# Order of VectorE's and ScalarE's work in the last attention steps and in the last feed-forward block of a hybrid decoder layer

## The chip, the cores and the metric

One Trainium2 chip, all 8 cores, one launch. Each core computes 128 of the 1,024 output rows; there is no exchange between cores. The metric is the device time of the slowest core in microseconds, the median of several runs.

## What is computed

A decoder layer on x (1 x 1024 x 1024, float32), conditioned by a vector c:

```
mod = c @ w_mod + b_mod          -> sh1, sc1, g1, sh2, sc2, g2
h = RMSNorm(x) * (1 + sc1) + sh1
u = h @ w_in, split among three mixers:
  conv: GLU -> causal depthwise conv, 31 taps -> LayerNorm -> silu -> W (512 x 1024)
  nsa : 8 heads, 2 key/value heads; compressed, selected and windowed attention, gated -> W
  lru : conv, 4 taps -> gated linear recurrence, times gelu(gate) -> W
merged = sum_b sigmoid(h @ W_merge_b + b_b) * y_b
x1 = x + g1 * (merged @ W_out)
h2 = RMSNorm(x1) * (1 + sc2) + sh2
x2 = x1 + g2 * ((silu(h2 @ Wa) * (h2 @ Wb)) @ W_ffn_out)        FFN width 2816
out = RMSNorm(x2)
```

## The kernel before

The program is written by hand: one instruction stream for each engine, joined by semaphores, each stream executed in its order. All weights flow from HBM as units of 512 KB through a ring of slots; SP issues all loads in one order, `UNITS`, and ahead of each load waits until the slot's earlier content was used.

**Attention steps.** A loop over `u` = 0 to 7 (`NST` = 8) stands in the stream of each engine. Steps with even `u` treat the selected keys of a pair of heads, odd ones the window and the compressed keys. TensorE does the scores of step `u + 1`, the transposes of the exponentials (`turn_p`) and their products with the values (`values`). Into each step it fits *fill* jobs (`FILL`, L444) that have nothing to do with attention: merge gates in steps 0 to 5, and in steps 6 and 7 the products of two branches with their output weights: `lru` half 0 and half 1 in step 6, `conv` half 0 and half 1 in step 7. Each is 8 matmuls of 128x128 by 512 at L1112. All fill jobs write the same PSUM bank, bank 7 (`PS[:, 7, :]`). So TensorE waits ahead of each (`fill_used`) until VectorE has read the former job out of the bank: `used(job)`, which for an output calls `add_branch` (L1701 for the first branch, L1705 and L1708 for the others). `conv` half 0 also needs `ln_silu` (L1748), which VectorE does at the start of step 7.

**Modulation rows.** VectorE also computes `c @ w_mod` for the later modulations: `mod_row` (L1546) is a dot product over a 128x1024 tile in one instruction (L1368), 24 of them out of three buffers `MP`, spread over the steps by `MOD_ROWS` (L453): three in step 6 (rows 19, 20, 21, counted from 0), two in step 7 (22, 23). SP loads each row (L491) once the row three before it was read. `ROWS_LATE` (L455) says how many of a step's rows stand behind `used(FILL[u][0])` and, in odd steps, `outputs(u)`; the others stand ahead of both. The last row of a vector is followed by `spread_diagonal` (L1564), and TensorE's `spread` (L1229) after step 7 needs it.

```python
                weights(u)
                rows_first = len(MOD_STEP[u]) - ROWS_LATE[u]
                for v, k in MOD_STEP[u][:rows_first]:
                    mod_row(v, k)
                used(FILL[u][0])
                ...
                if u % 2:
                    outputs(u)
                for v, k in MOD_STEP[u][rows_first:]:
                    mod_row(v, k)
                for job in FILL[u][1:]:
                    used(job)
```

**Feed-forward.** 11 blocks (`NF`) of 256 columns. TensorE's order is: in(i), transposes(i - 1), out(i - 2). in(i) is 24 matmuls (L1095), the transposes of the product are two (L1320), out(i) is 12 (L1333). Weights are split into a high and a low half: ScalarE copies the high one (`hi`, L395), VectorE subtracts it (`low`, L401), and both halves go through TensorE. Between these, in each block ScalarE does `silu(i)` (L864) and `f_high(i)` (FH, L870, the high half of the transposed product), and VectorE `product(i)` (FT, L1798) and `f_low(i)` (FL, L1802). The units of output weights are `fo{i}0` and `fo{i}1`. After the last block VectorE adds the result to x1 (L1823, L1824), and the final norm follows.

Of the kernel before, what the change touches and what calls it, by code (L numbers as in the profile page):

```python
# [48 lines left out]
NF = FFN // FB  # L49
# [98 lines left out]
def build(nc):  # L148
# [18 lines left out]
    with ctx:  # L167
# [117 lines left out]
        def col(name, i=0, n=1):  # L285
            a = COL[name][0] + i
            return COLS[:, a:a + n]
# [103 lines left out]
        def make_hi(act, name):  # L391

            wait_raw(act, name)
            slot_free(act, name, HI_BEFORE)
            act.activation(high_half(name), raw(name), ACT.Copy).then_inc(s["w_hi"], 1)  # L395
# [56 lines left out]

        MOD_ROWS = [2, 3, 3, 3, 4, 4, 3, 2]  # L453

        ROWS_LATE = [1, 1, 1, 1, 2, 2, 1, 1]  # L455
        MOD_STEP = [[divmod(KT + sum(MOD_ROWS[:u]) + i, KT) for i in range(n)] for u, n in enumerate(MOD_ROWS)]


# [133 lines left out]
        def _(act):  # L592
            hi = lambda name: make_hi(act, name)
# [266 lines left out]
            def silu(i):  # L860
                act.wait_ge(*unit_used(f"fi{i}3"))
                if i >= 2:
                    act.wait_ge(s["f_prod"], i - 1)
                act.activation(SA[:, i % 2, :], PS[:, i % 2, 0:FB], ACT.Silu).then_inc(s["f_silu"], 1)  # L864

            def f_high(i):
                act.wait_ge(s["ft_mm"], i + 1)
                if i >= 2:
                    act.wait_ge(*unit_used(f"fo{i - 2}1"))
                act.activation(FH[:, i % 2].rearrange("p a b -> p (a b)"), PS[:, 2 + i % 2, 0:FB], ACT.Copy).then_inc(s["f_hi"], 1)  # L870

            later = [name for name in UNITS[AT["fi13"] + 1:]]
            for i in range(NF):
                silu(i)
                for name in later[6 * i:6 * i + 3]:
                    hi(name)
                f_high(i)
                for name in later[6 * i + 3:6 * i + 6]:
                    hi(name)
            assert 6 * NF >= len(later)  # L880
            act.activation(SQ2[:, 1:2], col("valid"), ACT.Sqrt)
            for h in range(2):
                act.wait_ge(s["fin_ready"], h + 1)
# [464 lines left out]
        def _(dve):  # L1348
# [325 lines left out]
            def weights(u):  # L1674

                j, odd = divmod(u, 2)
                c = slice(1, 3) if odd else slice(0, 1)
                dve.wait_ge(s["att_ex"], EX[u])
                att.link(dve.reciprocal(RR[:, :, c], DEN[:, :, c]))
                gates = GT[:].rearrange("p (g j n) -> p g j n", g=2, j=GROUP)[:, :, j, c]  # L1680
                att.link(dve.tensor_tensor(RR[:, :, c], RR[:, :, c], gates, ALU.mult))
                if odd:
                    dve.tensor_tensor(RR[:, :, 2], RR[:, :, 2], ROWOK.to_broadcast([P, 2]), ALU.mult).then_inc(s["att_fr"], 1)
# [55 lines left out]
            for u in range(NST):  # L1739
# [17 lines left out]
# [3 lines that stand above are left out]
# [34 lines left out]
            def product(i):  # L1794
                dve.wait_ge(s["f_silu"], i + 1)
                if i >= 2:
                    dve.wait_ge(s["ft_mm"], i - 1)
                dve.tensor_tensor(FT[:, i % 2, :], SA[:, i % 2, :], PS[:, i % 2, FB:2 * FB], ALU.mult).then_inc(s["f_prod"], 1)  # L1798

            def f_low(i):  # L1800
                dve.wait_ge(s["f_hi"], i + 1)
                dve.tensor_tensor(FL[:, i % 2].rearrange("p a b -> p (a b)"), PS[:, 2 + i % 2, 0:FB],  # L1802
                                  FH[:, i % 2].rearrange("p a b -> p (a b)").bitcast(F32), ALU.subtract).then_inc(s["f_lo"], 1)
# [1 line left out]
            for k in QK:  # L1805
                low(f"fi1{k}")
            for i in range(NF):
                product(i)
                if i + 2 < NF:
                    for k in range(3):  # L1810
                        low(f"fi{i + 2}{k}")
                f_low(i)
                if i + 2 < NF:
                    low(f"fi{i + 2}3")
                low(f"fo{i}0")
                low(f"fo{i}1")
# [125 lines left out]
```

## Time and profile before

| | us |
|---|---|
| median of 3 runs | 451.13 |
| lowest | 451.04 |
| profiled execution, device time | 452.44 |
| its span (core 5, the slowest) | 450.5 |
| spans of the 8 cores | 442.0 to 450.5 |
| busy in the span: TensorE / VectorE / ScalarE | 419.3 / 343.5 / 230.1 |
| moved | 107.12 MB, mean 238 GB/s |

The span runs from a core's first to its last instruction; the device time adds what lies around it. Attention steps 6 and 7 lie at about 280 to 310 us, the feed-forward from about 341 us to the end. In a timeline each line has the start, the duration, engine, source line and operation, what it writes and reads, and in brackets how long its engine was idle before it and what ended that.

### The profile page before, as it was taken

To read this page: it belongs to the slowest core of one execution; us is meant where nothing else is said; L and a number is where in the kernel's file an instruction comes from. 1 tells how busy PE (TensorE), PEld (TensorE's weight loads), DVE (VectorE), ACT (ScalarE), POOL (GpSimd) and SP (SyncE) were. 2 spreads that over 40 slices of the span, in tenths; PEclk is the share of its full clock that TensorE was granted. 3 is DMA by queue.
4 is the path that set the end of the run, shared out by engine and by line. 5 is a ranking of instruction groups with operands and counts; after the bars stand their busy time and mean duration, and the time that the engine had idled before them with its cause. 6 is when DMAs were issued, how large, how long until landed. Compare 5 with 4: busy or idle time off the path is not lost.

```text
span 450.5 us, 5808 instructions; the slowest of 8 cores (442.0 to 450.5 us)
## 1 busy us (share of the span) xinstructions
PE 419.3 (93%) x2123; PEld 306.6 (68%) x2123; DVE 343.5 (76%) x611; ACT 230.1 (51%) x322; POOL 6.7 (1%) x26
## 2 busy tenths in 40 slices
PE   7799999999999999989999999699968999999973
PEld 5577889999998886545554555344427888888752
DVE  2798777999988559999869568635275799878864
ACT  3565043464087965444243335413158787677761
POOL 5000000000000000000000000000000000000000
PEclk9899999999999999989999999889995999999987
DMA  6998388133310999962999998994594999999941
GB/s 196 327 322 278 109 239 299 47 84 117 124 73 8 297 319 345 318 217 62 268 280 347 244 316 304 290 322 183 152 392 124 307 320 341 335 317 315 356 168 47
DMA packets 30270, 107.12 MB, mean 238 GB/s; under 512 B 3361, under 2 KB 4257, under 8 KB 30242
## 3 DMA queue, kind: packets, MB, share of 16 engines
q1 hardware_dynamic: 30242, 106.76, 72.8%
q8 instruction: 17, 0.28, 0.3%
q14 instruction: 11, 0.09, 0.1%
HBM read 106.22 MB, written 0.52 MB: 237 GB/s over the span
## 4 chain that ended last, share of the span: by engine, by line
PE 65%; DVE 14%; DMA 14%; ACT 3%; issue 3%; DVEq 0%; SPq 0%; ACTq 0%
PE PS L1112 14%; PE PS L978 13%; PE PS L1095 12%; PE PS L1333 6%; DMA WM<-mod 5%; DMA MP<-mod_rest 4%; DVE CACC L1543 4%; PE PS L897 4%; PE PS L1000 3%; DMA RAWU<-units 3%; PE PS L1179 2%; PE PS L1035 2%; PE PS L1165 2%; DVE WM L1368 2%; PE PS L1012 2%
## 5 line engine op out<-in xcount | busy, mean ns | idle before, releaser
L401 DVE TENSOR_TENSOR LOU<-RAWU,HIU 128x1024 fp32r<-128x1024 f32 x37 | 44.5, 1220 | 4.3 <-ACT HIU L395 4.0
L1368 DVE CUSTOM_DVE_ANT_0 MP<-MP,CROW,COLS 128x1024 f32<-128x1024 f32 x24 | 30.5, 1281 | 15.5 <-DMA MP<-mod_rest 15.4
L395 ACT ACTIVATE HIU<-RAWU 128x1024 fp32r<-128x1024 f32 x37 | 38.1, 1053 | 6.4 <-DMA RAWU<-units 6.2
L785 ACT ACTIVATE PT<-PS 128x512 f32<-128x512 f32 x28 | 15.7, 591 | 45.9 <-PE PS L1165 45.9
L1112 PE MATMUL PS<-RAWU,OWNH 128*128 128x512 f32 x72 | 35.6, 618 | 0.0
L1543 DVE SCALAR_TENSOR_TENSOR CACC<-CVI,COLS,CACC 128x128 f32<-128x128 f32 x120 | 32.3, 346 | 0.0
L897 PE MATMUL PS<-HH,HIU 128*128 128x512 f32 x64 | 26.3, 412 | 3.6 <-DVE HL L1405 3.6
L897 PE MATMUL PS<-HL,HIU 128*128 128x512 f32 x64 | 26.0, 406 | 0.0
L897 PE MATMUL PS<-HH,LOU 128*128 128x512 f32 x64 | 25.9, 405 | 0.0
L401 DVE TENSOR_TENSOR LOX<-RAWX,HIU 128x1024 fp32r<-128x1024 f32 x15 | 18.3, 1223 | 8.5 <-ACT HIU L395 8.2
L978 PE MATMUL PS<-HH,HIU 128*128 128x342 f32 (+1 forms) x128 | 23.9, 329 | 0.0
L401 DVE TENSOR_TENSOR LOU<-RAWU,HIX 128x1024 fp32r<-128x1024 f32 x18 | 21.6, 1220 | 2.9 <-ACT HIX L395 2.8
L1095 PE MATMUL PS<-HIU,H2H 128*128 128x512 f32 x52 | 21.8, 419 | 1.0 <-issue 1.0
L978 PE MATMUL PS<-HH,LOU 128*128 128x342 f32 (+1 forms) x128 | 22.5, 318 | 0.0
L978 PE MATMUL PS<-HL,HIU 128*128 128x342 f32 (+1 forms) x128 | 22.5, 318 | 0.0
L1095 PE MATMUL PS<-LOU,H2H 128*128 128x512 f32 x56 | 22.1, 394 | 0.0
L978 PEld LDWEIGHTS PS<-HH,HIU 128*128 128x128 f32 x128 | 20.3, 189 | 2.2 <-issue 2.2
L1095 PE MATMUL PS<-HIU,H2L 128*128 128x512 f32 x52 | 21.6, 415 | 0.0
L1368 DVE CUSTOM_DVE_ANT_0 WM<-WM,CROW,COLS 128x1024 f32<-128x1024 f32 x16 | 20.2, 1277 | 1.8 <-DMA WM<-mod 1.5
L1179 PEld LDWEIGHTS PS<-PT,V 128*64 128x64 f32 x208 | 10.9, 136 | 15.6 <-issue 12.6
L395 ACT ACTIVATE HIX<-RAWU 128x1024 fp32r<-128x1024 f32 x18 | 18.6, 1057 | 3.9 <-DMA RAWU<-units 3.9
L978 PEld LDWEIGHTS PS<-HH,LOU 128*128 128x128 f32 x128 | 20.5, 189 | 0.0
(307 smaller groups left out, 935.2 us busy)
## 6 DMA issues: line engine op xcount, KB each, us to landing
RAWU<-units SPq DMA_DIRECT2D x89, 512.0 KB, 10.9
MP<-mod_rest SPq DMA_DIRECT2D x24, 512.0 KB, 9.7
RAWX<-units SPq DMA_DIRECT2D x21, 512.0 KB, 9.7
WM<-mod SPq DMA_DIRECT2D x16, 512.0 KB, 9.6
RAWE<-units SPq DMA_DIRECT2D x16, 512.0 KB, 13.9
XT<-x_turned SPq DMA_DIRECT2D x8, 512.0 KB, 15.6
RAWU<-mod_rest SPq DMA_DIRECT2D x8, 512.0 KB, 7.3
RAWA<-units SPq DMA_DIRECT2D x8, 512.0 KB, 10.8
```

Of the source, the lines that this page charges most:

```text
L395: act.activation(high_half(name), raw(name), ACT.Copy).then_inc(s["w_hi"], 1)
L401: dve.tensor_tensor(low_half(name), raw(name), high_half(name).bitcast(F32), ALU.subtract).then_inc(s["w_lo"], 1)
L785: act.activation(PT[:, q % 2].rearrange("p a b -> p (a b)"), PS[:, 4 + TI[u, k] % 2, :], ACT.Copy).then_inc(s["att_ev"], 1)
L897: ins = pe.matmul(PS[:, 2 * c + b, :], w[:, k % 4, cs], h[:, k, b * HW:(b + 1) * HW], start=(k == 0 and i == 0), stop=(k == KT - 1 and i = ...
L978: last = pe.matmul(out, w[:, k, :], h[:, k, a:a + n], start=(i == 0), stop=(i == 3 * KT - 1))
L1000: last = pe.matmul(PS[:, 6 + half, :], WAX[c][:, a, :], XR[:, c % 2, half * HW:(half + 1) * HW], start=True, stop=True)
L1095: last = pe.matmul(out, h[:, k, :], w[:, i, cols], start=(n == 0), stop=(n == len(terms) - 1))
L1112: last = pe.matmul(out, h[:, k, :], w[:, i, :], start=(k == 0), stop=(k == nk - 1))
L1179: last = pe.matmul(PS[ds, 6, br * P:(br + 1) * P], v, PT[0:m, QI[u, k] % 2, 2 * i + g, :], start=(n == 0 or tiles[n - 1][0] != br), stop=( ...
L1333: last = pe.matmul(PS[:, 6 + h, :], y[:, i % 2, f, :], w[:, 0, h * HW:(h + 1) * HW], start=(i == 0 and f == 0 and n == 0), stop=(i == NF - ...
L1368: return dve.tensor_tensor_reduce(w, w, CROW[:], 1.0, bias, ALU.mult, ALU.add, out)
L1543: ins = dve.scalar_tensor_tensor(CACC[:, c, :], src, w, CACC[:, c, :], ALU.mult, ALU.add)
```

## The change

Two edits. The first changes two entries of `ROWS_LATE`: in step 6 all three modulation rows stand behind `used(lru half 0)`, in step 7 both stand behind `used(conv half 0)` and `outputs`. The second reorders ScalarE and VectorE in the last two feed-forward blocks: ScalarE does `silu(10)` after the first of the four last output-weight copies (`fo90`, `fo91`, `fo100`, `fo101`), ahead of `f_high(9)`, and `f_high(10)` ahead of the last copy; VectorE does `product(10)` right behind `product(9)`. TensorE's and SP's streams are as before.

```diff
-        ROWS_LATE = [1, 1, 1, 1, 2, 2, 1, 1]
+        ROWS_LATE = [1, 1, 1, 1, 2, 2, 3, 2]
...
-            for i in range(NF):
+            for i in range(NF - 2):
                 silu(i)
                 for name in later[6 * i:6 * i + 3]:
                     hi(name)
                 f_high(i)
                 for name in later[6 * i + 3:6 * i + 6]:
                     hi(name)
-            assert 6 * NF >= len(later)
+            last = later[6 * (NF - 2):]
+            assert len(last) == 4
+            silu(NF - 2)
+            hi(last[0])
+            silu(NF - 1)
+            f_high(NF - 2)
+            hi(last[1])
+            hi(last[2])
+            f_high(NF - 1)
+            hi(last[3])
...
             for i in range(NF):
-                product(i)
+                if i < NF - 1:
+                    product(i)
+                if i == NF - 2:
+                    product(NF - 1)
                 if i + 2 < NF:
```

## Rows read from the trace of the kernel before

**Rows 1.** Spans and mean granted TensorE clock of the cores

```profile
core 3: 450.1 us, clock 0.977
core 5: 450.5 us, clock 0.965
core 7: 449.7 us, clock 0.976
```

**Rows 2.** Timeline of VectorE, core 5, steps 6 and 7: start, duration, instruction, idle before

```profile
284.95 1.28 DVE L1368 CUSTOM_DVE_ANT_0 MP<-MP,CROW,COLS 128x1024 f32<-128x1024 f32 x1
...
287.84 1.28 DVE L1368 CUSTOM_DVE_ANT_0 MP<-MP,CROW,COLS 128x1024 f32<-128x1024 f32 x1 [1.59 <-DMA MP<-mod_rest]
...
291.66 1.28 DVE L1368 CUSTOM_DVE_ANT_0 MP<-MP,CROW,COLS 128x1024 f32<-128x1024 f32 x1 [1.93 <-DMA MP<-mod_rest]
...
296.51 0.69 DVE L1701 SCALAR_TENSOR_TENSOR MERGED<-GM,PS 128x512 f32<-128x512 f32 x1 [3.56 <-PE PS L1112]
297.35 0.69 DVE L1748 SCALAR_TENSOR_TENSOR CACC<-CSQ,CACC 128x512 f32<-128x512 f32 x1
...
298.44 1.28 DVE L1368 CUSTOM_DVE_ANT_0 MP<-MP,CROW,COLS 128x1024 f32<-128x1024 f32 x1
```

**Rows 3.** Timeline of TensorE, core 5, steps 6 and 7

```profile
280.77 3.70 PE L1112 MATMUL PS<-RAWB,HS 128*128 128x512 f32 x8
...
285.86 1.14 PE L1179 MATMUL PS<-PT,V 128*64 128x128 f32 x16 [0.96 <-ACT PT L785]
289.85 6.63 PE L1112 MATMUL PS<-RAWA,HS 128*128 128x512 f32 x8 [2.85 <-DVEq L1703]
...
299.42 3.70 PE L1112 MATMUL PS<-RAWU,CACC 128*128 128x512 f32 x8
```

**Rows 4.** Windows, core 5: us, busy (count) of five engines, clock, DMA share, GB/s

```profile
290.00:297.00 7.00, 7.00 (x15) 3.19 (x16) 1.78 (x3) 0.00 (x0) 0.00 (x0) 0.59 0.99 303
407.00:415.60 8.60, 8.60 (x40) 6.96 (x39) 6.92 (x7) 5.96 (x8) 0.00 (x0) 1.00 1.01 313
...
436.00:439.00 3.00, 3.00 (x8) 2.42 (x9) 1.90 (x3) 1.87 (x3) 0.00 (x0) 0.50 0.02 5
```

**Rows 5.** Timelines of TensorE and VectorE, core 3, step 6 and start of 7

```profile
287.29 1.14 PE L1179 MATMUL PS<-PT,V 128*64 128x128 f32 x16 [0.97 <-ACT PT L785]
289.59 5.22 PE L1112 MATMUL PS<-RAWA,HS 128*128 128x512 f32 x8 [1.16 <-DVEq L1703]
...
297.76 3.70 PE L1112 MATMUL PS<-RAWU,CACC 128*128 128x512 f32 x8
...
291.58 1.28 DVE L1368 CUSTOM_DVE_ANT_0 MP<-MP,CROW,COLS 128x1024 f32<-128x1024 f32 x1 [2.10 <-DMA MP<-mod_rest]
```

**Rows 6.** Waits of SP's queue, core 5, 280 to 451: total us, times, longest

```profile
SPq L480 <- PE PS L1095: 50.6, 39, 9.2
```

**Rows 7.** Timeline of ScalarE, core 5, last block

```profile
431.51 1.06 ACT L395 ACTIVATE HIU<-RAWU 128x1024 fp32r<-128x1024 f32 x1 [0.18 <-DMA RAWU<-units]
432.48 0.37 ACT L870 ACTIVATE FH<-PS 128x256 fp32r<-128x256 f32 x1
```

**Rows 8.** Timeline of VectorE, core 5, last block

```profile
432.88 0.42 DVE L1802 TENSOR_TENSOR FL<-PS,FH 128x256 fp32r<-128x256 f32 x1 [2.49 <-ACT FH L870]
433.22 2.35 DVE L401 TENSOR_TENSOR LOU<-RAWU,HIU 128x1024 fp32r<-128x1024 f32 x2
435.49 0.41 DVE L1798 TENSOR_TENSOR FT<-SA,PS 128x256 f32<-128x256 f32 x1
...
442.13 0.69 DVE L1823 TENSOR_TENSOR OUTR<-PS,G2B 128x512 f32<-128x512 f32 x1 [2.34 <-PE PS L1333]
```

**Rows 9.** Timeline of TensorE, core 5, transposes of block 10

```profile
435.96 0.69 PE L1320 MATMUL PS<-IDENT,FT 128*128 128x128 f32 x2 [2.29 <-DVE FT L1798]
```

**Rows 10.** Timeline of TensorE, core 3, transposes of block 10

```profile
435.48 0.44 PE L1320 MATMUL PS<-IDENT,FT 128*128 128x128 f32 x2 [3.92 <-DVE FT L1798]
```

## The prediction

> **What bounds the kernel now.** I read four views in this order. The spans of the cores come first: core 5 ends last, with cores 3 and 7 less than 1 us behind it [rows 1], so a gain has to appear in all three. The chain of waits of core 5 then shows which stage leans on what; the timelines of VectorE and TensorE over the two last attention steps, and of ScalarE, VectorE and TensorE over the last block, show the waits themselves; the windows give clock and transfer share.
>
> Step 6 of attention. VectorE finishes the factors of step 6 at about 284.9 us and reads a modulation row at 284.95. The next row hasn't landed; it starts at 287.84 after 1.59 us of idle time [rows 2]. Only behind it does VectorE read bank 7 (the 8 products of `lru` half 0), although TensorE had written that bank at 280.77 + 3.70 = 284.47 [rows 3]. TensorE may not overwrite the bank before that. It has nothing else from 285.86 + 1.14 = 287.0 until 289.85, and then its 8 products take 6.63 us where the same 8 took 3.70 [rows 3]: over 290 to 297 us the granted clock is 0.59, so most of that stretch is at 1.2 GHz and not 2.4 [rows 4]. TensorE had been mostly idle just before. Core 3 shows the same with other numbers: products may start at 287.29 + 1.14 = 288.4, start at 289.59 and take 5.22 [rows 5].
>
> The feed-forward blocks. TensorE is busy all the time (8.60 of 8.60 us, clock 1.00), with the transfers also at full share (1.01, 313 GB/s) [rows 4]. Loads wait for slots that TensorE frees, the longest wait being 9.2 us [rows 6].
>
> The last block. ScalarE copies the high halves of output weights in order and stands waiting for their transfers: the third of four starts at 431.51, and the FH of block 9 follows only at 432.48 [rows 7]. VectorE, in order too, waits 2.49 us for that FH, then does it, two low halves, and only then the product of block 10 at 435.49 [rows 8]. TensorE finished its preceding work at about 433.5 and stands still until that product arrives (2.29 us of idle before 435.96) [rows 9]; from 436 to 439 us its clock is 0.50 [rows 4]. The first final row operation starts at 442.13 [rows 8]: 6.17 us after the transposes.
>
> **Part one, ROWS_LATE from 1, 1 to 3, 2.** No instruction is added and no transfer changes its place on SP's queue. In step 6 all three rows now stand behind the reading of `lru` half 0; in step 7 both stand behind the reading of `conv` half 0 and `outputs`.
>
> Core 5, step 6. VectorE reads the bank at 284.95, done by 285.65. TensorE is then bound by its own work and starts `lru` half 1 at 287.0 rather than 289.85: 2.85 us. I take its 8 products at 3.70 us, since the halt before them is gone: 287.0 + 3.7 = 290.7, against 296.48. If the clock falls nonetheless they take up to 6.63. VectorE now has row 19 (its first of the step) at 285.65 to 286.9, row 20 at 287.84 to 289.05, and row 21, which landed at 291.66, until 292.87 [rows 2]. The reading of half 1 stands behind row 21, so it begins at 292.9, not 290.7. So 2.2 us of the gain goes to a transfer that was hidden until now. Then follow, as before, reading and silu product: 297.35 - 296.51 + 0.69 = 1.53 us [rows 2], so `conv` half 0 starts at 294.4 instead of 299.42 [rows 3]. Part one gives core 5 5.0 us.
>
> Core 3. Products of half 1 run from 288.4 to 292.1; the same turns and values follow as before (297.76 - 289.59 - 5.22 = 2.95) [rows 5], so `conv` half 0 starts at 295.05 instead of 297.76: 2.7 us. Row 21 landed there at 291.58 [rows 5], so VectorE gets the reading and silu done by 291.6 + 1.2 + 1.5 = 294.3, in time.
>
> Step 7. Row 22, at 298.44 before [rows 2], moves behind `outputs`, and one more row of 1.2 us precedes the diagonal and the reading of `conv` half 1. TensorE does 8 `conv` products and 8 spreads (3.7 + 1.8) after `conv` half 0 before it wants that diagonal; VectorE's queue (branch read, `outputs`, two rows, diagonal, 1.4 + 1.5 + 2.4 + 1.2 = 6.5) starts with the end of half 0, and TensorE reaches the diagonal 1.3 + 3.7 + 1.8 = 6.8 us after it. So 0.3 us is to spare: cost nothing; without this cover, up to 1.2 us. SP: row 22 may be loaded after row 19 was read, which is 0.7 us later; row 23 hangs on row 20, which waits for its own landing anyway. The skip loads, `wo` and block 0 of the feed-forward stand behind row 23 on SP's queue, and so don't move by this. They then wait for slots that TensorE frees, which come earlier by what TensorE gained.
>
> Does this pass through 110 us of feed-forward? Issues wait for TensorE [rows 6], so a common shift moves both. But the transfers are at full share [rows 4], and a block asks for 3 MB in about 8.6 us, some 365 GB/s, above the 313 that the window shows; the stage lives on its lead. Lower bound of what passes: nothing; upper: everything. I take nearly everything, as the stage's start is set by a slot freed by TensorE, and leave the rest to the range.
> The Trainium skill (HBM Reference, Specifications) says that the two cores of a domain share bandwidth, about 358 GB/s each with both streaming and about 425 for one alone. The 313 GB/s lies below that. By this rule a late core that draws nearer its neighbour would lose time in which it streams alone; that speaks against this change and is the mechanism of the first rival.
>
> **Part two, silu and product of block 10 ahead.** Again nothing is added: ScalarE has silu(10) behind one copy, VectorE product(10) behind product(9). TensorE does block 10's first products before block 9's transposes, so silu(10) never holds FH(9) back by more than its own 0.37 us, as every FH comes after them.
>
> Core 5. silu(10) at about 430.2, product(10) by 431.0. FH(9) by 431.25 instead of 432.85. The third copy still waits until 431.51. TensorE's transposes of block 10 come straight after block 8's output, at 433.5. VectorE: FL(9) from 431.3, two low halves to 434.05 at 1.2 each (2.35 for two [rows 8]), FL(10) behind TensorE's transposes and FH(10), 434.3 to 434.65, two more low halves to 437.05. TensorE needs the last of these at 433.85 + 2.8 + 0.7 = 437.3. So it runs through, VectorE 0.2 us ahead of it, and the first half of the output ends at about 438.1 rather than 442.1. Check from the other side: the halt saved is 2.4 us, and 3.00 us at clock 0.50 [rows 4] cost 1.5; sum 3.9. I take 4.0. What is late next is FL(10) with the low halves of fo10, on VectorE. If the clock falls anyway, 2.4 remains.
>
> Core 3 had a halt of 3.92 us at that place [rows 10], so up to 3.92 + 1.5 = 5.4; but its VectorE queue can't end so early (its copies wait for transfers longer). I take 4.6, between 4.0 and 5.4.
>
> **Sum.** Core 5: 450.5 - 5.0 - 4.0 = 441.5. Core 3: 450.1 - 2.7 - 4.6 = 442.8, which now ends last. Core 7 I put with core 3. The profiled execution had 452.44 us, 1.94 around its span: 442.8 + 1.94 = 444.7, that is 7.7 less. The median of the runs is 451.13; less 7.7 it is 443.4 us. This is 1.7% faster, just inside the 2% which is about what a measurement of this kernel can tell from no change.
>
> **Rivals.**
> 1. Transfers eat part one. For: full share throughout, 365 asked and 313 given. Against: loads wait for slots. Then only part two stays: 451.1 - 4.2 = 446.9. Chance 0.12.
> 2. Last landings eat part two: the final copies wait for transfers [rows 7]; if the last lands 3 to 4 us late relative to TensorE, its low half is late. Against: the third landed at 431.5, and the fourth followed without idle time. Only part one: 451.1 - 3.0 = 448.1. Chance 0.07.
> 3. Core 5's gain is that of all late cores, as where a row comes late differs from one execution to the next: 451.1 - 9.5 = 441.6 and below, faster than 2%. For: core 5 is the slowest and has the largest stall; cores 3 and 7 could have had it. Against: core 3's own rows give only 2.7. Chance 0.28.
> 4. Slower. A row that lands late now holds the reading of bank 7. In step 6, row 21 had reserve until 295.3 (296.5 less its 1.2 us); now each us past 289.5 costs one. Both rows of step 7 are ahead of `conv` half 1's reading. Break-even is a landing 5.0 + 4.0 = 9 us later than 291.66; 2% slower needs 18 us later, time 460. Against: rows landed within a few us of their due time. Chance 0.02.
> Forecast: 0.51.
>
> Range for 8 in 10: from 440.3 (rival 3, with 1.3 of spread) to 447.4, which takes in rival 1. Faster by over 2% means below 442.1: rival 3 and a little of the forecast's lower side, 0.30. Slower 0.02. Within 2%: 0.68.
>
> **What would show it.** Step 6: the reading of half 0 right behind the factors; 8 products of `lru` half 1 at 3.7 us; then a wait of VectorE for a row's transfer, with silu behind it. Step 7: spreads without a wait. Tail: no halt of TensorE ahead of the last transposes, clock 1.00 there, about 4.7 us from transposes to final row operation. From the end of attention to the last load the duration should be as before within 1 us. Wrong would be: a clock of 0.5 in either place; longer feed-forward blocks; another core, untouched by both, ending last.

## The result and the profile after

The changed kernel takes 447.01 us (median); the ratio to the kernel before is 0.9874, 95% interval 0.9825 to 0.9922: 1.3% faster, 5.7 us of 451. The ratio leaves out the executions of either kernel in which some cores were granted a lower clock (up to 499 us). I had forecast 443.4 us, 7.7 us less, in a range of 440.3 to 447.4. The range holds the time and the interval lies clear of 1, which my chances, most of them on "within 2%", didn't say. Both halts that the change aims at are gone; the sum was too large.

Spans and clocks of four cores of the changed kernel's profiled execution; they answer to [rows 1].

```profile
core 3: 438.3 us, clock 0.979
core 4: 447.0 us, clock 0.981
core 5: 440.4 us, clock 0.986
...
core 7: 443.3 us, clock 0.982
```

Another core ends last, by 3.7 us. The mean of the eight spans is 441.3 us; it was 447.0 before. That difference is 5.7 us too; since the eight spans scatter, each mean is known to about 1 us, so agreement to a tenth is partly luck.

**Steps 6 and 7.** VectorE of core 5 in the changed kernel (from L880 on, the line numbers of the kernel are larger by 9 or more), to be held against [rows 2].

```profile
282.82 0.69 DVE L1710 SCALAR_TENSOR_TENSOR MERGED<-GM,PS 128x512 f32<-128x512 f32 x1
...
286.95 1.28 DVE L1377 CUSTOM_DVE_ANT_0 MP<-MP,CROW,COLS 128x1024 f32<-128x1024 f32 x1 [0.76 <-DMA MP<-mod_rest]
288.54 0.69 DVE L1710 SCALAR_TENSOR_TENSOR MERGED<-GM,PS 128x512 f32<-128x512 f32 x1 [0.30 <-PE PS L1121]
289.38 0.69 DVE L1757 SCALAR_TENSOR_TENSOR CACC<-CSQ,CACC 128x512 f32<-128x512 f32 x1
```

TensorE of core 5 in the same stretch, against [rows 3].

```profile
278.63 3.70 PE L1121 MATMUL PS<-RAWB,HS 128*128 128x512 f32 x8
283.74 1.14 PE L1188 MATMUL PS<-PT,V 128*64 128x128 f32 x16 [0.97 <-ACT PT L785]
284.81 3.70 PE L1121 MATMUL PS<-RAWA,HS 128*128 128x512 f32 x8
...
291.45 3.70 PE L1121 MATMUL PS<-RAWU,CACC 128*128 128x512 f32 x8
```

`lru` half 1 follows without idle time and at full speed. From the start of `lru` half 0 to that of `conv` half 0 it is 291.45 - 278.63 = 12.8 us here and on the seven other cores; before it was 14.0 to 18.6, mean 15.2. So part one gives 2.4 us on the mean core, 5.8 on core 5 and 1.2 on the cores with the shortest stretch. VectorE still waits 0.76 us for a row, but half 1 of `lru` isn't ready then either.

Core 5 was the exception before. VectorE and then TensorE of core 0 in the kernel before:

```profile
282.20 1.28 DVE L1368 CUSTOM_DVE_ANT_0 MP<-MP,CROW,COLS 128x1024 f32<-128x1024 f32 x1
...
283.41 1.28 DVE L1368 CUSTOM_DVE_ANT_0 MP<-MP,CROW,COLS 128x1024 f32<-128x1024 f32 x1
...
284.62 0.68 DVE L1701 SCALAR_TENSOR_TENSOR MERGED<-GM,PS 128x512 f32<-128x512 f32 x1
```

```profile
285.41 3.70 PE L1112 MATMUL PS<-RAWA,HS 128*128 128x512 f32 x8 [1.16 <-DVEq L1703]
```

Both rows had landed and VectorE never stands still; TensorE waits 1.16 us because the bank is read behind two rows' own work. So it is on 39 of the 40 cores in the profiles of the kernel before and of e5, e7, e11 and e15 (below), which keep the old entry for step 6: a halt of 1.15 to 1.17 us. (In e2 and e4, which keep it too, it is 0.18 us on the cores with the lowest clock and 1.16 on the others.) Only core 5 of the kernel before waits longer, 2.85 us, for a row's transfer. What differs otherwise is the clock behind the same halt: the 8 products take 3.70 us on 26 of the 40 cores and 5.2 to 5.4 on 13. No run here shows what decides that.

**The last block.** VectorE of core 5 in the changed kernel, against [rows 8].

```profile
423.65 0.41 DVE L1807 TENSOR_TENSOR FT<-SA,PS 128x256 f32<-128x256 f32 x1
425.16 0.42 DVE L1807 TENSOR_TENSOR FT<-SA,PS 128x256 f32<-128x256 f32 x1 [1.10 <-ACT SA L864]
425.50 0.41 DVE L1811 TENSOR_TENSOR FL<-PS,FH 128x256 fp32r<-128x256 f32 x1
425.84 2.35 DVE L401 TENSOR_TENSOR LOU<-RAWU,HIU 128x1024 fp32r<-128x1024 f32 x2
...
432.04 0.69 DVE L1835 TENSOR_TENSOR OUTR<-PS,G2B 128x512 f32<-128x512 f32 x1 [1.14 <-PE PS L1342]
```

TensorE of core 5, transposes of blocks 9 and 10, against [rows 9].

```profile
424.37 0.38 PE L1329 MATMUL PS<-IDENT,FT 128*128 128x128 f32 x2
427.37 0.38 PE L1329 MATMUL PS<-IDENT,FT 128*128 128x128 f32 x2
```

The product of block 10 comes before FL(9), no idle time stands ahead of the last transposes (2.29 us before), and the first final row operation follows them after 432.04 - 427.37 = 4.7 us (6.17 before). From the end of the last input product to that operation it is 13.0 us on the mean core before and 8.7 after: 4.3 us. The feed-forward ahead of it went from 89.3 to 89.8 us in the mean of the cores, so 2.4 + 4.3 - 0.5 = 6.2. The mean core also starts `lru` half 0 0.3 us later than before and needs 0.3 us more between `conv` half 0 and the feed-forward, which leaves about the 5.7.

**The core that ends last.** TensorE and then ScalarE of core 4 in the changed kernel.

```profile
429.38 0.44 PE L1329 MATMUL PS<-IDENT,FT 128*128 128x128 f32 x2 [1.84 <-DVE FT L1807]
...
430.68 0.63 PE L1342 MATMUL PS<-HIU,FH 128*128 128x512 f32 x1
```

```profile
426.68 1.06 ACT L395 ACTIVATE HIU<-RAWU 128x1024 fp32r<-128x1024 f32 x1 [1.64 <-DMA RAWU<-units]
```

Core 4's weight unit `fo81` landed late. silu(9) and product(9) stand behind it, so TensorE halts before the transposes of block 9; the clock of 427 to 434 us is 0.76. It is the same kind of halt one block earlier, and from attention's end to its own core 4 needs 132.3 us where the seven others need 128.4 to 129.9. This makes about half of its delay: of the 5.7 us that core 4 ends behind the mean core, 2.7 were there before step 6 (it starts `lru` half 0 at 282.77 us, the mean core at 280.06).

### The profile page after: what moved, and what is told of

It reads as the page before. It is cut to its first block, busy times and chain, and to the rows that moved or that the text cites. A ratio compares the mean times of both kernels' runs of the same rounds, so it can differ in the third digit from the quotient of the medians.

```text
span 447.0 us, 5807 instructions; the slowest of 8 cores (438.3 to 447.0 us)
## 1 busy us (share of the span) xinstructions
PE 414.1 (93%) x2123; PEld 303.3 (68%) x2123; DVE 343.6 (77%) x611; ACT 230.5 (52%) x322; POOL 6.7 (2%) x26
## 4 chain that ended last, share of the span: by engine, by line
PE 65%; DVE 15%; DMA 12%; ACT 4%; issue 3%; SPq 0%; DVEq 0%; ACTq 0%
PE PS L987 13%; PE PS L1121 13%; PE PS L1104 9%; PE PS L906 9%; DMA RAWU<-units 7%; DVE CACC L1552 6%; PE PS L1342 5%; PE PS L1009 3%; DMA MP<-mod_rest 3%; DMA XT<-x_turned 2%; PE PS L1188 2%; PE PS L1044 2%; PE PS L1021 2%; PE PS L1174 1%; DVE PBS L1676 1%
## 5 line engine op out<-in xcount | busy, mean ns | idle before, releaser
L395 ACT ACTIVATE HIX<-RAWU 128x1024 fp32r<-128x1024 f32 x18 | 18.6, 1058 | 5.5 <-DMA RAWU<-units 5.4
```

## The experiments

**The parts one by one, first set.** e1 is the kernel before with `ROWS_LATE = [1, 1, 1, 1, 2, 2, 3, 2]` alone, e2 with the new order of the last block alone, e3 the changed kernel. e4 puts work into TensorE's halt:

```diff
             for i in range(NF + 2):
                 if i < NF:
                     ffn_in(i)
+                if i == NF:
+                    for _ in range(5):
+                        pe.matmul(PS[:, 4, :], ONES[:], DIAG[1][:, 0:4, :].rearrange("p a b -> p (a b)"), start=True, stop=True)
                 if 1 <= i <= NF:
                     ffn_turn(i - 1)
```

> The kernel before with only the two entries of ROWS_LATE changed. In the trace of the changed kernel, from the first product of lru half 0 to the first of conv half 0 it takes 12.8 us on every core (12.7 to 12.9), where before it took 14.0 to 18.6 (mean 15.2). Theory A (what part one gives passes through the feed-forward whole): the slowest core gains about what the late cores gained, 2.5 to 4 us, ratio about 0.993. Theory B (the transfers are the bound of the feed-forward and eat part one): under 1 us, ratio 0.998 to 1.0, and the time from the first feed-forward product to the last input product grows from 89 us to 91 or more. In both the halt ahead of the last transposes stays, at about 6 to 7 us behind the last input product.

> The kernel before with only the last block's silu, product and FH reordered. From the end of the last input product to the first final row operation: 13.1 us mean before, 8.7 in the changed kernel. Theory A: this is independent of part one, 4.4 us, ratio 0.990. Rival (the halt is only moved: with the order mended the last landings become the limit): under 2.5 us, and VectorE or ScalarE wait for transfers of fo100 or fo101 while TensorE stands still ahead of its last 12 products.

> The changed kernel itself, on the same chip as its parts. If the parts add: 2.5 to 4 us and 4.4 us, 7 to 8 us, ratio 0.983 to 0.985. If they share a limit (which core ends last is set by late transfers in the feed-forward, as on core 4 of the profiled execution of the changed kernel, 132.3 us from attention's end to its own against 128.4 to 129.9 on the seven others): 5 to 6 us, ratio 0.987 to 0.989.

> The kernel before, with five products of 128x128 by 512 into a free PSUM bank put into TensorE's stream ahead of the transposes of block 10; they take 5 x 0.43 = 2.2 us of the halt of 2.3 to 3.9 us that TensorE has there, and nothing reads them. If the halt costs its length and, on top, the lower clock after it (0.50 over 3 us on core 5): the halt stays, but the last 18 products take 4.2 to 4.7 us and not 5.4 to 6, so 1.2 to 1.5 us less in the cores that had the low clock, ratio 0.997. If the low clock there is no loss (the products wait for low halves anyway): no change.

On this chip the kernel before took 476.91 us, and parts and whole 476.84, 476.27 and 476.18; e4 took 481.14. Most cores were granted a mean clock of 0.87 to 0.95 in all of these, the kernel before among them, and the medians of parts and whole lie within 0.2% of it. The timelines do say something. `lru` half 0 to `conv` half 0 took 12.8 to 14.3 us in e1 and 14.0 to 15.8 in e2. And from last input product to first final row operation it took 9.1 to 9.2 us in e1, which still has the old order there, and 8.5 in e2. Neither theory of e2 had that: with the old order the halt is 0.38 us here, not 2.3 to 3.9. The feed-forward took 97 to 99 us, with TensorE never idle. e4 had a mistake of mine: a product of this shape is logged as two lines, so five take 4.3 us, longer than any halt.

**Three products in the halt.** As e4, with `range(3)`.

> As e4, with three products where e4 had five. I had counted one product at 0.43 us, but the spreads of the kernel, of the same shape, are logged as two lines of 0.43 each, so that five take 4.3 us, more than the halt of 2.3 to 3.9 us; three take 2.6. Clock theory: the last 18 products follow the transposes of block 10 in 4.7 us and not 6.2 (core 5 of the kernel before: 435.96 to 442.13), up to 1.5 us less on cores that had the low clock there, ratio 0.996 to 0.998. Rival (the low clock costs nothing, as the products wait for low halves): ratio 1.000 to 1.002, and TensorE idle inside the last 18 products.

Ratio 1.0082 (1.0046 to 1.0118), slower, which neither theory had as a whole. Its cores explain it. Six of the eight in the profiled execution had a mean clock of 0.941 to 0.946; such cores have next to no halt to fill (0.38 us in e1 and e10), so the three products are nearly pure cost. On such cores the mean span over all executions of e5 is 2.6 us above that of the kernel before (453.1, 450.5), on the cores at 0.965 and more it is 1.1 us below (443.7, 444.8; standard error 0.5). TensorE of core 3, one of the latter: the three added products (six lines in the log), the transposes, and then the window behind them, whose clock is the 1.00 near its end.

```profile
425.84 2.74 PE L1343 MATMUL PS<-DIAG,ONES 128*128 128x512 f32 x6
428.79 0.44 PE L1320 MATMUL PS<-IDENT,FT 128*128 128x128 f32 x2 [0.21 <-DVE FT L1801]
```

```profile
429.00:433.50 4.50, 4.50 (x22) 3.61 (x21) 2.69 (x3) 1.87 (x3) 0.00 (x0) 1.00 0.00 0
```

From these transposes to the first final row operation it takes 433.5 - 428.8 = 4.7 us, where core 3 of the kernel before took 6.3. With TensorE busy in the halt the clock behind it stays at 1.00 (2.4 GHz), which is worth 1.1 to 1.6 us though the transposes come no earlier: the clock theory holds where there is a halt.

**The parts again, beside each other.**

> Only the two entries of ROWS_LATE, as e1; on the chip of e1 the cores granted a clock of 0.8 to 0.9 in the feed-forward hid what the parts do. Now the gain is expected to depend on the clock: on every core lru half 0 to conv half 0 in 12.8 us (14.0 to 18.6 before). It passes through the feed-forward whichever limit holds there: ratio 0.993 to 0.996. Rival (transfers eat it): ratio 0.998 to 1.0 and a feed-forward longer by 1.5 us or more.

> Only the last block reordered, as e2. Clock theory: on cores with clock 1.00 in the feed-forward, from the last input product to the first final row operation 8.4 to 8.9 us (13 before), ratio 0.990 where all cores are such; on cores granted about 0.8 there TensorE is slower than the transfers, the halt isn't there even before, and the stretch takes 8.5 us where it took 9.1 with the old order (e1, e2): 0.6 us, ratio 0.998. Rival (the gain of part two is the same at any clock): 0.990 in both.

> The changed kernel beside its parts. The parts touch different stretches, so their gains add: the ratio is e6 plus e7 less 1, within 0.002. Rival (they share a limit, the core that ends last being set by late transfers): smaller than the sum by 0.003 or more.

> The changed kernel with the same idea in blocks 8 and 9: ScalarE does silu(8) and silu(9), VectorE product(8) and product(9) ahead of the copies and low halves of the output weights that come before them now. In the profiled execution of the changed kernel TensorE stood still 1.7 to 4.4 us in the feed-forward, most of it ahead of the transposes, waiting for a product that waited behind a weight unit's transfer (core 4: 428.91, behind a unit that landed at 426.68). If that is what costs: 1 to 2 us less than the changed kernel, ratio 0.982 to 0.985 where all cores have clock 1.00. If only transfers limit: as the changed kernel, the wait moving from the transposes to the output products. On cores at 0.8: as the changed kernel.

e9 does in blocks 8 and 9 what the change does in block 10 (`AHEAD` is 7):

```diff
                 f_high(i)
-                for name in later[6 * i + 3:6 * i + 6]:
+                hi(later[6 * i + 3])
+                if i >= AHEAD:
+                    silu(i + 1)
+                for name in later[6 * i + 4:6 * i + 6]:
                     hi(name)
...
+                if 7 <= i < NF - 2:
+                    product(i + 1)
                 low(f"fo{i}0")
```

Ratios: part one 0.9970 (0.9942 to 0.9998), part two 0.9978 (0.9949 to 1.0006), both 0.9949 (0.9913 to 0.9984), e9 0.9957 (0.9928 to 0.9985). 0.9970 + 0.9978 - 1 = 0.9948: the parts add. Nearly all cores of these executions had a mean clock of 0.92 to 0.94. Part two has the 0.998 that the clock theory gave for such cores. Part one lies between the two ranges of e6, though its stretch is 12.9 us as expected, against 14.5 in e7; what becomes of the gain is seen below. The rival of e7, the same 4 us at any clock, falls: the stretch at the end takes 8.5 us in e6 and 7.5 in e7.

**Both kinds of core in one execution.**

> As e6, to be read by the clock of the cores in the feed-forward. On cores with clock 1.00 there: halt before the last transposes as in the kernel before (from last input product to first final row operation 12 to 14 us), 12.8 us from lru half 0 to conv half 0. Whole time, if the slowest cores are of that kind: ratio 0.992 to 0.996. On cores at about 0.8 (feed-forward 96 us and more): 8.5 to 9.2 us for the first stretch, ratio 0.996 to 0.998 as in e6.

> As e7. On cores with clock 1.00 in the feed-forward the stretch from last input product to first final row operation is 8.4 to 8.9 us against 12 to 14 in e10 on the same chip, and the whole time has ratio 0.990 if the slowest cores are such; on cores at about 0.8: 7.5 to 8.5 against 8.5 to 9.2, ratio 0.998. Rival (the gain doesn't hang on the clock but on when transfers land): the stretch differs by 4 us on slow-clock cores as well.

> As e9. With clock 1.00 in the feed-forward, TensorE's idle time there (1.7 to 4.4 us in the changed kernel) shrinks to under 1 us if it waits for products behind transfers, and the ratio is that of the changed kernel less 0.002 to 0.004 (0.984 to 0.986). If the transfers themselves are late: the idle time stays in sum, and moves from the transposes to the input or output products; ratio 0.987.

> The changed kernel again, read by kind of core. In e10 to e12 the spans of cores with mean clock of 0.965 and more averaged 444.8 us before, 443.4 with part one, 440.0 with part two; of cores at 0.93 to 0.955 450.5, 449.1 and 449.7. If the parts add: 438.6 on the first kind (6.2 less than before) and 448.4 on the second (2.1 less). If they share a limit: 440 and more on the first kind.

The feed-forward in the executions of e10 and e13, window 355 to 415 us (columns as in [rows 4]): first core 0, then core 4 of e10, then core 4 of e13.

```profile
355.00:415.00 60.00, 60.00 (x237) 49.78 (x236) 48.53 (x53) 39.49 (x52) 0.00 (x0) 0.81 1.00 330
```

```profile
355.00:415.00 60.00, 59.70 (x267) 48.24 (x266) 53.17 (x57) 44.52 (x54) 0.00 (x0) 1.00 1.01 333
```

```profile
355.00:415.00 60.00, 60.00 (x236) 49.77 (x236) 48.56 (x52) 39.75 (x52) 0.00 (x0) 0.81 1.00 330
```

One core is granted 1.00 and logs 267 products in 60 us; another, in the same execution, 0.81 (between the two levels of 1.2 and 2.4 GHz) and 237. The transfers run at the same rate in both. A core at 0.81 has its last units in time, and what it waits for is TensorE: of ScalarE's timeline in e10, core 0 (0.81), the FH of block 9 and its idle time; then core 0 of e11, the silu of block 10.

```profile
433.04 0.38 ACT L870 ACTIVATE FH<-PS 128x256 fp32r<-128x256 f32 x1 [3.38 <-PE PS L1320]
```

```profile
433.70 0.38 ACT L864 ACTIVATE SA<-PS 128x256 f32<-128x256 f32 x1 [5.01 <-PE PS L1104]
```

And TensorE ahead of the transposes of block 10 in e10, which has the old order at the end: core 0 (0.81), then core 5 (1.00).

```profile
436.53 0.49 PE L1320 MATMUL PS<-IDENT,FT 128*128 128x128 f32 x2 [0.38 <-DVE FT L1798]
```

```profile
426.04 0.69 PE L1320 MATMUL PS<-IDENT,FT 128*128 128x128 f32 x2 [3.45 <-DVE FT L1798]
```

The halt is 0.38 us on the one and 3.45 on the other. From last input product to first final row operation the cores at 1.00 took 14.3 us in e10 and 7.6 to 8.2 in e11, those at 0.81 9.1 and 8.5. So the gain of part two hangs on the clock of the feed-forward, and the rival of e11, 4 us on either kind, falls. Then I grouped the spans of all cores in all executions of e10 to e16 (one chip) by the core's mean clock: 0.965 and more, or 0.930 to 0.955.

| kernel | 0.965 and more: mean span, cores | 0.930 to 0.955 |
|---|---|---|
| before (with e10 to e12) | 444.8, 76 | 450.5, 108 |
| before (with e13 to e16) | 444.9, 92 | 450.4, 146 |
| part one (e10) | 443.4, 28 | 449.1, 66 |
| part two (e11) | 440.0, 26 | 449.7, 18 |
| both (e13) | 438.6, 40 | 448.7, 72 |
| ahead from block 8 (e12) | 438.4, 24 | 448.5, 76 |
| ahead in all blocks (e14) | 438.6, 22 | 448.2, 56 |
| ScalarE's order only (e15) | 441.5, 48 | 450.5, 64 |
| entry of step 6 only (e16) | 443.5, 20 | 448.8, 72 |

The standard error of these means is 0.2 to 0.5 us on the left and 0.1 to 0.3 on the right. On cores at full clock the change gives 444.9 - 438.6 = 6.3 us, 1.4 by part one and 4.8 by part two; the parts add (6.2). On the others it gives 1.7, of 1.4 by part one and 0.7 by part two. The chip's whole time is that of the slowest core, and nearly every execution there had cores at 0.94; e10 has ratio 0.9974 (0.9961 to 0.9988), e13 0.9988 (0.9972 to 1.0003), e12 0.9964 (0.9944 to 0.9984). The interval of e13 holds 1: on this chip the change can't be told from none by the whole time, only by the groups of cores. e11, with six executions, has no ratio.

The table also answers whether the feed-forward eats part one. In the 32 cores of e5, e7, e11 and e15, which have the old entry for step 6, `lru` half 0 to `conv` half 0 took 14.6 us in the mean, and with the new one (e6, e8 to e10, e12 to e14, e16) 12.9. Of these 1.7 us, 1.4 reach the end of the core, on either kind.

**What of each part matters.** e14 has silu and product ahead in all blocks; e15 has the new order of ScalarE with VectorE's old one; e16 is `ROWS_LATE = [1, 1, 1, 1, 2, 2, 3, 1]`.

> As e12, with silu and product ahead of the output weights' copies in all blocks. If TensorE waits for products behind transfers: 0.5 to 1.5 us less than e13 on cores of the first kind, and idle time of TensorE in the feed-forward under 0.5 us. If the transfers are late themselves: as e13 within 0.5 us. On cores of the second kind: as e13.

> Kernel before with ScalarE's new order only: silu(10), FH(9) and FH(10) earlier, but VectorE still does product(10) behind FL(9) and the two low halves of fo9. The product then waits for the copy of fo91 and two subtractions: on core 5's times 434.1 instead of 435.5 before and 431.0 with both. TensorE's halt shrinks by 1.4 us of its 2.4 at first sight, and the low clock after it may be gone: 2 to 3 us of the 4.8 on cores of the first kind. If ScalarE's order were all that matters: 4.8. On cores of the second kind, up to 0.7 us or worse by one low half, since TensorE waits for the transposes' input there: at most 1 us slower than part two.

> Kernel before with ROWS_LATE[6] = 3 only. In step 6 TensorE's wait for bank 7 (1.17 us, in some cores 2.85) and the low clock after it go with this entry alone, so nearly all of part one: 1.4 us on either kind of core, lru half 0 to conv half 0 in 12.8 us. Rival: row 22, still ahead of the reading of conv half 0 in step 7, waits for its transfer (it did for up to 2 us in the kernel before, behind TensorE's 8 products): then conv half 1 starts later and 0.5 to 1 us of it is lost.

e15: 444.9 - 441.5 = 3.4 us of the 4.8, somewhat more than expected. Its product of block 10 still stands behind the low halves (core 0, VectorE), and TensorE waits 0.74 us instead of 2 to 4:

```profile
426.79 2.35 DVE L401 TENSOR_TENSOR LOU<-RAWU,HIU 128x1024 fp32r<-128x1024 f32 x2
429.06 0.41 DVE L1807 TENSOR_TENSOR FT<-SA,PS 128x256 f32<-128x256 f32 x1
```

```profile
429.53 0.44 PE L1329 MATMUL PS<-IDENT,FT 128*128 128x128 f32 x2 [0.74 <-DVE FT L1807]
```

The other 1.4, known to about 0.6, is put down to VectorE's order, which was not run alone. On the second kind of core e15 gains nothing (450.5, 450.4), so there the 0.7 needs VectorE's order. e16: all of part one (1.4 and 1.6 us) comes from step 6; the 2 of step 7 gives and costs nothing measurable. The rival, a row's transfer that delays step 7 by 0.5 to 1 us, falls: row 22 waited up to 3.58 us in e16, and on that core alone `conv` half 1 was late, by 0.3 us. The ratios of e15 and e16 are 0.9979 (0.9950 to 1.0007) and 0.9981 (0.9962 to 1.0000).

e14 and e12 against e13: within 0.2 us at full clock, 0.5 or less at 0.94. In e14 the transposes of core 0 never wait; what is left of TensorE's waits stands ahead of the output products:

```profile
PE PS L1346 <- DVE LOX L401: 1.0, 1, 1.0
```

That is the low half of the last output unit; ScalarE's copy ahead of it starts at 425.40 us after 1.25 us of waiting for the transfer. So with the product moved, the wait is for the transfer itself. e14 is the fastest kernel that was run on that chip (0.9953, 0.9930 to 0.9976), but it can't be told from the changed kernel at full clock.

## Why the prediction was right or wrong

- **Which core sets the end (Sum): wrong, and the cause of the miss.** I took 5.0 and 4.0 us off core 5 and 2.7 and 4.6 off core 3, and called the later of them the end: 442.8 us, 7.7 less. Cores 5 and 3 did gain that and more (440.4 and 438.3 us), but another core ended last, at 447.0. A late core is late partly by the stretch that the change shortens (18.6 us on core 5, 14.0 on four others), and which core is late differs between executions. In the six executions that the ratio uses, the last core of the changed kernel ends 1.7 to 5.7 us behind the mean of the eight, 3.0 on average; my 442.8 left 1.5. What fits is the mean over the cores: 2.4 + 4.3, less 0.5 in the feed-forward and 0.6 elsewhere, which is the kernel's 5.7 us. Core 4 ends last in part by a cause that I had priced for the end only (the late landing of rival 2, one block earlier), in part by having been late before step 6.
- **Part one, 5.0 and 2.7 us: true of these two cores (5.8 and 2.8), too large for the kernel.** The mean core of that profile gains 2.4, and in the later runs, where no core had the 2.85 us halt of core 5, 1.7 in its stretch and 1.4 at the end. The late row, on which the 5.0 of core 5 rests, was 1 core of 40. The other 39 wait 1.16 us for VectorE's own work, 13 of them with a low clock behind it.
- **Products of `lru` half 1 at 3.70 us, right behind TensorE's own work: right**, on all eight cores.
- **The 2.2 us that a late row would take back on core 5: not seen.** VectorE's wait for row 21 was 0.76 us there. On cores 7 and 0 it was 2.16 and 2.40 us and still cost nothing, as TensorE had turns and values to do.
- **Step 7 at no cost: right.** From `conv` half 0 to the end of the attention outputs 19.0 us before, 19.1 after; e16 confirms it.
- **Feed-forward passes the shift on: right within 0.5 us.** Rival 1 falls: part one alone shortens its stretch by 1.7 us and the core by 1.4, at full clock and at 0.81.
- **Part two, 4.0 on core 5: the mechanism right, the size somewhat low** (4.4 on that core and 4.3 on the mean core in the first pair of profiles, 4.8 at full clock in e11). The split into 2.4 us of halt and about 1.5 of clock fits: filling the halt without shortening it gave 1.1 us, with a standard error of 0.5.
- **TensorE's own clock as a condition: missing.** The profile before had 1.00 in the feed-forward on the core I read. At 0.81 the stage takes 97 to 99 us instead of 87 to 89 (e10 to e16), the transfers have time, and part two shrinks to 0.7 us. No rival of mine had this.
- **"2% is about what can be told": too coarse.** The interval of the result is 0.5% to either side, and 1.3% is clear of it. With 0.68 on "within 2%" I called a change small that the measurement sees plainly.
- **What stays open.** The parts were not run beside the comparison that gave the 5.7 us, so its split into 2.4 and 4.3 rests on one profile of each kernel.

## What to carry to other kernels

An in-order engine that stands at a late transfer, or is busy with work that nobody waits for yet, delays everything behind it, so the small operation that another engine waits for goes first. The halt costs its length and often, not always, a stretch at half clock behind it: here behind 13 of 39 halts of 1.16 us, and 7 of the 8 halts of 2.3 to 3.9 us at the end of the kernel before. Work out the gain as a mean over the cores and give the last core no more than that, since its extra stall can be another core's next time. And read the granted clock of the stage before pricing a wait for a transfer: where TensorE is slower, the same wait may not exist.

## What the runs showed of the hardware that wasn't expected

In one execution some cores run the feed-forward at a granted clock of 1.00 and others at 0.81. In e13 it was cores 0 to 3 against 4 to 7, in e10 cores 4 and 5 against the six others, so it goes by pairs and not by dies, and the pairs change between executions. In 219 executions (the changed kernel's ten behind the result, e1 to e5, e10 to e16 and the kernel before beside these) the mean clocks of cores 0 and 1, 2 and 3, 4 and 5, 6 and 7 never differ by more than 0.014, while in 146 of them the two pairs of a die differ by more than 0.02. The Trainium skill (TensorE: Matmul & The Clock Gate, Part 1: The HAM clock gate) tells of a peak-current limiter that takes a whole die to 13/16 of 2.4 GHz, 1.95 GHz. The value agrees with the 0.81 here; the extent doesn't, as cores 4 and 5 of e10 kept 1.00 beside 6 and 7 on their die, and there the measurement decides. For a kernel timed by its slowest core this weighs about as much as the change: 450.4 against 444.9 us, where the change gives 6.3 at full clock and 1.7 at 0.81.
